# A hybrid SSD and pooling layer on 8 cores: the order of decay broadcasts, exponentials and squares inside a mixer step

## What was changed

No instruction is added or taken out, and no size changes; only the order within each engine's step does. The four decay broadcasts of a unit, and VectorE's adds on them, go to the end of the unit's own projection step. ScalarE begins the next step with the exponentials of these (`decay_w`), then takes the paired ones (`decay_e`), the first pre-activations, the squares of `u2` and the copies of turned tokens. VectorE's `y_add` follows `y_out` at once. TensorE's group norm sum goes ahead of projection 4. GpSimd fills `lbm` in two halves around `gate_y`.

```diff
 # pe_program, mixer
             if u1:
-                decay(u1, (0, 1))
-            if un:
-                proj(un, (0,))
-            if u1:
-                decay(u1, (2, 3))
                 decay_pair(u1, (0, 1))
             if un:
-                proj(un, (1,))
+                proj(un, (0, 1))
...
-            if un:
-                proj(un, (4,))
             if u2:
                 group_norm(u2, k.narrow)
             if s3:
                 group_norm(s3, k.narrow if i < 18 else (7,))
+            if un:
+                proj(un, (4,))
+            if un and i:
+                decay(un, (0, 1))
             if un:
                 proj(un, (5,))
...
+            if un and i:
+                decay(un, (2, 3))
             if s1:
                 y_state(s1, 1)
...
                 conv_s(s0)
+            if i == 0:
+                decay(un, (0, 1, 2, 3))
 # act_program, mixer
             if u1:
+                decay_w(u1)
                 decay_e(u1)
...
                 pre(s0, (0, 1))
+            if u2:
+                square(u2)
             if u1:
                 to_tokens(u1)
             if s1:
                 to_tokens_s(s1)
-            if u1:
-                decay_w(u1)
-            if s1:
                 decay_w(s1)
             if i == 17 and sb.first:
                 pool_v(sb, 2)
-            if u2:
-                square(u2)
 # dve_program, mixer
             if u2:
                 y_out(u2)
-            if u1:
-                decay(u1)
+                y_add(u2)
...
-            if u2:
-                y_add(u2)
...
+            if un:
+                decay(un)
             if u2:
                 group_norm(u2)
 # pool_program, mixer
-            if s1:
-                lbm(s1)
             if un and un.p == 0 and i:
                 diag(sb, un.g)
+            if s1:
+                lbm(s1)
+            if un:
+                lbm(un, (0, 1))
             if u2:
                 gate_y(u2)
+            if un:
+                lbm(un, (2, 3))
...
-            if un:
-                lbm(un)
```

More of the change, by code:

```diff
@@ L1697, in pair_sel, with lbm @@
         e.tensor_copy(k.sel2[0:96, :, :], k.sel[:, 4 * g:4 * g + 4].unsqueeze(2).to_broadcast([96, 4, 64])).then_inc(pool_done.up(('sel2', sb.s, g)), 1)
-    def lbm(un):
+    def lbm(un, rs=(0, 1, 2, 3)):
         u, n, nch, g = un.u, un.n, un.nch, un.g
@@ L1708, in lbm @@
             return
-        for r in range(4):
+        for r in rs:
             if un.i:
@@ L1781, in mixer @@
                 e.tensor_copy(k.tail16[:, 7, :, :], k.pre16[:, :, 512:515]).then_inc(pool_done.up(('tailsave', (0, 7, 1))), 1)
+            if un and un.p == 0 and i:
+                diag(sb, un.g)
             if s1:
                 lbm(s1)
-            if un and un.p == 0 and i:
-                diag(sb, un.g)
+            if un:
+                lbm(un, (0, 1))
             if u2:
                 gate_y(u2)
+            if un:
+                lbm(un, (2, 3))
             if s1:
```

## The computation

```python
a_cs = jnp.cumsum(dt * A, axis=2)
decay = jnp.exp(jnp.where(causal, a_cs[:, :, :, None] - a_cs[:, :, None, :], -jnp.inf))
cb = jnp.einsum('bcqgn,bcsgn->bcqsg', Cm, Bm)
y_diag = einsum(cb[..., None] * decay * dt, x)
xw = (exp(a_cs[:, :, -1:] - a_cs) * dt)[..., None] * x
st = jnp.einsum('bcsgn,bcsgrp->bcgrpn', Bm, xw)              # states of a chunk, then a scan over chunks
y_off = jnp.einsum('bcqgn,cbgrpn->bcqgrp', Cm, h_prev) * jnp.exp(a_cs)[..., None]
y = rmsnorm_by_group((y_diag + y_off + d_skip * x) * silu(z))
```

## Where the time went without the edit

| | us |
|---|---|
| time before, median of 3 runs | 2463.14 (2412.59 to 2730.72) |
| time of the profiled execution | 2413.32 |
| its span, slowest of 8 cores | 2411.8 (the cores: 2402.7 to 2411.8) |
| PE busy | 2249.0 (93%) |
| DVE busy | 1076.8 (45%) |
| ACT busy | 958.9 (40%) |
| POOL busy | 645.1 (27%) |
| PE's share of the chain that ended last | 76% |

### One profiled run, no edit

The page is one execution under the profiler, slowest core; times in us unless marked ns, Lnnn a source line. Parts: engine busy times, 40 slices in busy tenths (PEclk is TensorE's granted clock), DMA queues, the critical chain, the costliest instruction groups (busy, mean ns, idle before and its releaser), DMA issues.

```text
span 2411.8 us, 38019 instructions; the slowest of 8 cores (2402.7 to 2411.8 us)
## 1 busy us (share of the span) xinstructions
PE 2249.0 (93%) x13170; PEld 1103.0 (46%) x13170; DVE 1076.8 (45%) x2060; ACT 958.9 (40%) x1729; POOL 645.1 (27%) x664
## 2 busy tenths in 40 slices
PE   6999999998999999999999988898986999999996
PEld 2444444444444444434555444454543555445553
DVE  2121477777722412145221467777776423422134
ACT  3110477888321311145110267777773311311124
POOL 2001145554210000022000127777662100000003
PEclk9999899999999999999999989999987999999998
DMA  9846323342676754667634716787768764443422
GB/s 153 110 64 77 88 27 43 38 51 38 79 90 121 105 71 65 88 138 153 125 52 63 130 54 135 146 162 143 152 157 155 104 117 70 71 70 53 71 45 79
DMA packets 246697, 226.42 MB, mean 94 GB/s; under 512 B 50832, under 2 KB 213104, under 8 KB 246384
## 3 DMA queue, kind: packets, MB, share of 16 engines
q0 software_dynamic: 207248, 139.78, 44.9%
q1 hardware_dynamic: 39264, 84.22, 11.3%
HBM read 323.58 MB, written 40.15 MB: 151 GB/s over the span
## 4 chain that ended last, share of the span: by engine, by line
PE 76%; DVE 8%; ACT 7%; issue 5%; DMA 1%; POOL 1%; SPq 0%; DVEq 0%; ACTq 0%; POOLq 0%
PE bank L363 76%; DVE sb_xn L1210 1%; DVE sb_arena L1396 1%; DVE sb_arena L1372 1%; ACT sb_arena L930 1%; DMA sb_arena<-xT 1%; DVE sb_arena L1210 1%; ACT sb_arena L985 1%; ACT sb_arena L884 1%; ACT sb_arena L807 1%; DVE sb_arena L1325 1%; ACT sb_arena L892 1%; ACT sb_arena L958 1%; DMA sb_arena<-pool 1%; POOL sb_arena L1720 1%
## 5 line engine op out<-in xcount | busy, mean ns | idle before, releaser
L363 PE MATMUL bank<-sb_xn,sb_wsl 128*128 128x512 bf16 (+1 forms) x5232 | 1035.4, 353 | 27.2 <-ACT sb_arena L1028 11.8
L363 PEld LDWEIGHTS bank<-sb_xn,sb_wsl 128*128 128x128 bf16 x5232 | 472.4, 99 | 531.7 <-issue 69.8
L363 PE MATMUL bank<-sb_arena 128*128 128x512 bf16 (+6 forms) x3432 | 527.2, 302 | 73.7 <-ACT sb_arena L985 23.0
L363 PE MATMUL bank<-sb_arena,sb_wsl 128*128 128x512 bf16 (+1 forms) x2096 | 406.0, 349 | 1.1 <-DVE sb_arena L1587 0.9
L363 PEld LDWEIGHTS bank<-sb_arena 128*128 128x128 bf16 (+2 forms) x3432 | 253.6, 100 | 317.3 <-issue 120.9
L1220 DVE TENSOR_TENSOR sb_arena<-bank,sb_arena 128x512 bf16<-128x512 f32 (+1 forms) x220 | 134.2, 611 | 479.7 <-PE bank L363 477.1
L828 ACT ACTIVATE sb_arena<-bank 128x512 f32<-128x512 f32 (+1 forms) x220 | 117.0, 533 | 505.5 <-PE bank L363 474.6
L363 PEld LDWEIGHTS bank<-sb_arena,sb_wsl 128*128 128x128 bf16 x2096 | 190.5, 99 | 200.6 <-issue 3.6
L363 PE MATMUL bank<-sb_xn,sb_arena 128*128 128x512 bf16 (+1 forms) x1168 | 225.9, 349 | 1.7 <-DVE sb_xn L1210 1.5
L807 ACT ACTIVATE sb_arena<-sb_arena 128x512 bf16<-128x512 f32 (+1 forms) x200 | 100.3, 556 | 287.3 <-DVE sb_arena L1232 220.3
L1232 DVE SCALAR_TENSOR_TENSOR sb_arena<-bank,sb_arena 128x512 f32<-128x512 f32 (+1 forms) x80 | 48.9, 611 | 244.8 <-PE bank L363 244.8
(11 more groups left out here) (152 smaller groups left out, 1937.4 us busy)
## 6 DMA issues: line engine op xcount, KB each, us to landing
sb_wsl<-w_gu POOLq DMA_DIRECT2D x25, 1024.0 KB, 17.5
sb_wsl<-w_in POOLq DMA_DIRECT2D x48, 512.0 KB, 12.2
sb_arena<-ssm SPq DMA_DIRECT2D x32, 512.0 KB, 6.8
o_ssm_s<-sb_arena SPq DMA_DIRECT2D x32, 512.0 KB, 7.2
sb_arena<-w_gu POOLq DMA_DIRECT2D x13, 1024.0 KB, 14.5
sb_wsl<-w_d POOLq DMA_DIRECT2D x9, 1024.0 KB, 11.6
sb_wsl<-w_in POOLq DMA_DIRECT2D x32, 256.0 KB, 12.7
hscr<-sb_arena SPq DMA_DIRECT2D x4, 2048.0 KB, 9.8
```

The lines of the kernel that those rows point to most:

```text
L363: return e.matmul(out, l, r, start=start, stop=stop)
```

## Timing with the edit

New time over old: 1.0203, so slower.

| | before | after |
|---|---|---|
| times compared, us | 2412.59, 2413.60 | 2461.64 to 2462.73 (4 runs) |
| profiled execution, its span | 2413.32, 2411.8 | 2462.53, 2461.0 |
| PE busy | 2249.0 | 2259.2 |
| granted clock over 360 to 600 us | 1.00 | 0.96 |

The kernel became slower: the ratio of after to before is 1.0203, 95% interval 1.0179 to 1.0228, or 49 us.

What follows compares the result with a forecast made beforehand. TensorE was taken to bound both mixers, with only its idle time to win. Waits of 16.2 + 6.8 + 12.7 = 35.7 us, less about 9 us for new waits, gave 27 us net: 2413 - 27 = 2386 us, range 2362 to 2414.

Steps and rivals of the forecast that it cites:

- TensorE bounds the mixers and only its idle time can be won: Both mixers: TensorE busy 36.28 of 40 us in the second, its work unchanged, so some 3.7 us there can be won.
- The wait for the SiLU of projection 4: Convolution waits for ScalarE's SiLU to free a dense bank: 16.2 us in the first mixer, 6.8 in the second; nearly all goes.
- The copies, the group norm and the SiLU come some 2 us earlier: ScalarE's step: 2.28 us of exponentials move into its 4.48 us idle time, so the work behind them starts earlier.
- 9 us for new waits: Deduction of about 9 us: VectorE's 2.5 us of adds move from slack after the outputs to the step's crowded end.
- The sum of 35.7 us won: TensorE's waits expected to go in both mixers: 16.2 + 6.8 + 12.7 us.
- The three waits that the sum counted: SiLU waits in the first mixer (16.2 us) and second (6.8), and the second's pre-activation copy waits without the longest (12.7).
- the mixer's entry: Second mixer: the longest pre-activation copy wait, taken as its entry; leaving it out reduced 18.1 us to 12.7.
- The strongest rival: VectorE's adds delay its next outputs 2.5 us in 32 steps; TensorE waits at four narrow banks; about 2457 us, no separate chance.
- The clock: TensorE's granted clock of 0.96 may recover 1 to 2 us in some stretches if it idles less; inside the range.

## Looking back

### Why the prediction was wrong

The forecast was a gain of 27 us, 2386 us, with a range of 2362 to 2414; the changed kernel takes 2462 us, 2.0% more than before.

The main cause of the loss is one of the change's moves: ScalarE's squares were put ahead of the copies of turned tokens in its queue. The squares need GpSimd's gate product, the copies do not, but the queue is in order, so the copies now wait for the gate too, and behind them the weighting of x, the chunk states and TensorE. With the squares alone put back, the changed kernel took 2375.65 and 2376.85 us, 86 us less; with the squares alone moved in the kernel before, that one took 2469 to 2472 us, 60 us more. (The 86 us are 83 when each kernel is set beside its own times of before.)

Point by point:

- TensorE bounds the mixers and only its idle time can be won: right in the main. Its busy time moved little (2249 us before, 2259 after), its idle time from 163 to 202 us.
- The wait for the SiLU of projection 4 goes: right. The 16.2 us of the first mixer do not appear after the change.
- "The copies, the group norm and the SiLU come some 2 us earlier", since 2.28 us of exponentials move into ScalarE's idle time, with 9 us taken off for new waits, all of them VectorE's: this is the step that failed. It counted only work moving out from in front of the copies, and put at nothing that the squares, 1.2 us of work with a wait of their own, moved in ahead of them; this term measured 83 to 86 us. The copies of pre-activations 2 and 3 started 0.5 to 1.7 us earlier after VectorE's first output than before (11.0 and 9.8 us after it, against 11.5). The copies of turned tokens, for which the chunk states wait, started 1.4 to 2.7 us later (8.4 and 9.65 us, against 7.0). The trace before showed the danger: there the gate product ended at 465.50 us (462.69 and 2.81), and the token copy of the same step had started at 463.94.
- That GpSimd had got two more things in front of the gate, half of the mask fill and, in every second step, 3.61 us of diagonals that now meet an earlier gate, was not priced either. With the gate ahead of the fill the kernel took 2417 us, 45 us less.
- The sum of 35.7 us won less 9 us for new waits, 27 us net: near for the rest of the change, but in part by luck. With the squares put back the kernel was 34 us faster than before. The three waits that the sum counted (16.2, 6.8 and 12.7 us) are gone there, and the longest wait for a pre-activation copy, left out as the mixer's entry, is still there with 5.5 us. The new waits are more than the 9 us: in the second mixer TensorE waits 11.5 us behind VectorE's state scan and 7.6 us behind its sample adds, against 0.6 and 3.3 us before. In all its idle time fell by 25 us (162.8 to 137.8), and its busy time by 13 us, where the forecast had 1 to 2 us for the clock.
- The strongest rival was given as about 2457 us, near the measured time, but by a mechanism that did not act: VectorE's decay adds at the end of the step would push back its next outputs by 2.5 us in each of 32 steps, 80 us in all. In the second mixer TensorE's waits for these outputs are 6.6 us, against 5.9 before, and the adds are still there in the kernel of 2376 us. Whether they are behind the 11.5 and 7.6 us was not tried apart.
- The clock: over 360 to 600 us TensorE's granted clock was 0.96 of the upper of its two levels (1.2 and 2.4 GHz), against 1.00 before and 0.99 with the squares put back. This can be part of the loss, as the busy time rose by 10 us for the same matmuls, but it is not what makes it: in the kernel before with the squares alone moved the clock over the same stretch was 1.00, and the loss was larger.

How the 86 us divide was measured with squares that stood early but did not wait, being taken of other data: 2398 us. So 64 us are the wait for the gate, and 22 us what the squares cost in front of the copies without it, of which 8 us are in the first mixer. In the first mixer a step took 18.2 to 18.5 us with the squares late, 18.9 us with them early and without a wait, and 20.7 and 23.1 us in the changed kernel.

### What to carry to other kernels

In an in-order queue an instruction brings its wait along. Before an instruction is moved ahead of others, find in the trace when its last input is ready; if that is later than the start of those it overtakes, they all inherit its wait. Then follow what depends on the overtaken ones: here a copy led, over VectorE's weighting of x, to the engine that bounds the kernel. And when several moves come in one change, price each alone: here one of them cost some 85 us and hid a gain of 34.

### What the hardware showed that was not expected

VectorE's `y_add`, which adds the two parts of the output (two f32 inputs in SBUF), took 681 ns in the median before, with GpSimd idle and waiting for it. After the change it runs beside GpSimd's tensor_tensor instructions, and takes 1500 ns. The line in the kernel before and in the changed one (min/median/max in ns):

```profile
L1298 DVE TENSOR_TENSOR sb_arena<-sb_arena x64: 677/681/693, 324.9 to 1818.0; 128x512 f32<-128x512 f32 x64
```

```profile
L1297 DVE TENSOR_TENSOR sb_arena<-sb_arena x64: 684/1500/1533, 325.1 to 1866.9; 128x512 f32<-128x512 f32 x64
```

GpSimd's mask fill beside it rose as well, from at most 1094 to at most 1497 ns. In one step of the changed kernel the first add starts at 455.05 us while GpSimd's diagonals run until 456.00, and the two adds end at 458.01, at 1.5 us each. This fits instructions that shut each other out rather than share. The Trainium skill's page "SBUF — State Buffer", section "Who interferes with whom", says that a VectorE instruction with two SBUF inputs contends with a GpSimd instruction that reads SBUF, and of the shared port pair that "it's an exclusive lock"; the trace agrees, with 681 against 1500 ns. With GpSimd's gate product ahead of its mask fill, GpSimd again mostly waits for the adds, and their median is 692 ns. What the longer adds cost the kernel was not measured apart: with the squares put back the median is still 1500 ns, and that kernel is the fastest of all.
